# Other places on the DMA queue for mixer weights, conditioning refills and residual rows, and other steps for the casts

## The diff under test

Seven things move; the number of bytes and the products stay as they were. The mixer weights K and the rotary table `cs` are asked for at step 19 of the first products, before at output steps 7 and 10. O0 is asked for at step 3 of the next job's first products, before at output step 11. Q moves from output step 7 to 8, Y from 9 to 11. The refills of the conditioning buffers are asked for two steps later. Residual loads and stores are asked for one step later. The casts of K, O0 and the whole of FFN 2 move, so that those of FFN 2 all stand in steps 2 to 20 of jobs 3 to 5 (22 and up are output steps).

```diff
-MIX_CASTS = {... (1, 17): "Y", (1, 32): "K", (2, 25): "O0", (3, 2): "O1"}
-CASTS = {3: (6, 11, 16, 21, 26, 31), 4: (3, 9, 15, 21, 27, 31), 5: (4, 10, 16, 22, 28)}
+MIX_CASTS = {... (1, 17): "Y", (1, 20): "K", (1, 32): "O0", (3, 2): "O1"}
+CASTS = {3: (5, 8, 11, 14, 17, 20), 4: (2, 6, 10, 13, 16, 19), 5: (2, 6, 10, 14, 18)}
...
             def mods(j, ph, s):
-                if (j, ph, s) in MOD_SUM and loaded[0] < len(pieces):
+                if ph == "o" and s < 2:
+                    ph, s = "g", s + NF
+                if (j, ph, s - 2) in MOD_SUM and loaded[0] < len(pieces):
                     load_mod(*pieces[loaded[0]])
...
                         for k in range(2, 4 * NBK[j - 1]):
-                            if ats[k - 2] == f - 1:
+                            if ats[k - 2] == f - 2:
                                 load_res(j - 1, k)
                         for k in range(4 * NBK[j - 1]):
-                            if ats[k] == f - 1:
+                            if ats[k] == f - 2:
                                 store_res(j - 1, k)
...
+                    if m is not None and f == 3:
+                        load_mw(m, "O0")
                     if m is not None and f == 17:
                         load_mw(m, "O1")
+                    if mn is not None and f == 19:
+                        load_mw(mn, "K")
+                        if mn == 0:
+                            SP.wait_ge(d_ropest, 32)
+                        else:
+                            SP.wait_ge(s_rope, 6 * 4 * mn)
+                        SP.dma_start(out=cs[:], in_=rope_d[:, :, mn * 128:(mn + 1) * 128]).then_inc(CS[mn][0], 16)
...
-                        elif k == 7:
+                        elif k == 8:
                             load_mw(mn, "Q")
-                            load_mw(mn, "K")
-                        elif k == 9:
+                        elif k == 11:
                             load_mw(mn, "Y")
-                        elif k == 10:
-                            if mn == 0:
-                                SP.wait_ge(d_ropest, 32)
-                            else:
-                                SP.wait_ge(s_rope, 6 * 4 * mn)
-                            SP.dma_start(out=cs[:], in_=rope_d[:, :, mn * 128:(mn + 1) * 128]).then_inc(CS[mn][0], 16)
-                        elif k == 11:
-                            load_mw(mn, "O0")
```

More of the change, by code:

```diff
@@ L127 @@
 FSQ = {1: {47: 0, 48: 1, 50: 2, 51: 3}, 2: {47: 0, 48: 1, 53: 2, 54: 3}}
-MIX_CASTS = {(1, 1): "F", (1, 5): "V", (1, 9): "G", (1, 13): "Q", (1, 17): "Y", (1, 32): "K", (2, 25): "O0", (3, 2): "O1"}
-CASTS = {3: (6, 11, 16, 21, 26, 31), 4: (3, 9, 15, 21, 27, 31), 5: (4, 10, 16, 22, 28)}
+MIX_CASTS = {(1, 1): "F", (1, 5): "V", (1, 9): "G", (1, 13): "Q", (1, 17): "Y", (1, 20): "K", (1, 32): "O0", (3, 2): "O1"}
+CASTS = {3: (5, 8, 11, 14, 17, 20), 4: (2, 6, 10, 13, 16, 19), 5: (2, 6, 10, 14, 18)}
 WHEN = {}
```

## The computation

```python
# D_MODEL 1024, BATCH 8, SEQ 4096, DEPTH 1, D_FF 2816, chunks of 64
c_act = jax.nn.silu(c)
mod = (c_act @ w_cond + b_cond)[:, None, :]                  # (B, 1, 9 * 1024)
sh1, sc1, gt1, sh2, sc2, gt2, sh3, sc3, gt3 = jnp.split(mod, 9, axis=-1)
h = _rmsnorm(x, norm_pre[0]) * (1.0 + sc1) + sh1             # FFN 1
y = _swiglu(h, ffn_w_in[0], ffn_w_out[0])                    # (silu(gate) * up) @ w_out
x = x + 0.5 * gt1 * _rmsnorm(y, norm_post[0])
h = _rmsnorm(x, norm_pre[1]) * (1.0 + sc2) + sh2             # token mixer
aq, ak, av, hq, hf, hi, hg = jnp.split(h @ w_mix_in, PROJ_OFFSETS, axis=-1)
aq, ak = rope(aq), rope(ak)                                  # 8 query heads, 2 key heads of 64
attn = sliding_window_attention(aq, ak, av, sinks)           # own chunk and two before it
rec = _hgrn2(hq, hf, hi, hg, lower_bound, gnorm_gain)        # gated recurrence, 4 heads of 128
y = jnp.concatenate([attn, rec], axis=-1) @ w_mix_out
x = x + gt2 * _rmsnorm(y, norm_post[1])
h = _rmsnorm(x, norm_pre[2]) * (1.0 + sc3) + sh3             # FFN 2
y = _swiglu(h, ffn_w_in[1], ffn_w_out[1])
x = x + 0.5 * gt3 * _rmsnorm(y, norm_post[2])
```

## Baseline

| what | before |
|---|---|
| time, three runs | median 2548.9 us (2539.51 to 2821.25) |
| profiled execution | 2540.5 us; span of core 6, the slowest: 2539.5 us |
| spans of cores 0 to 7 | 2511.8, 2536.6, 2538.8, 2513.0, 2535.0, 2508.7, 2539.5, 2513.6 us |
| granted clock of cores 0 to 7 | 0.996, 0.985, 0.985, 0.997, 0.991, 0.998, 0.991, 0.998 |
| busy, core 6 | PE 2425.4 us (96%), DVE 1387.9 us, ACT 927.1 us, POOL 206.6 us |
| DMA share, core 6 | 0.85 from 720 to 830 us, 0.84 from 1000 to 1200 us, 0.57 from 1400 to 1600 us |

### Profiler output for the unedited kernel

The page is one execution under the profiler, slowest core; times in us unless marked ns, Lnnn a source line. Parts: engine busy times, 40 slices in busy tenths (PEclk is TensorE's granted clock), DMA queues, the critical chain, the costliest instruction groups (busy, mean ns, idle before and its releaser), DMA issues.

```text
span 2539.5 us, 41538 instructions; the slowest of 8 cores (2508.7 to 2539.5 us)
## 1 busy us (share of the span) xinstructions
PE 2425.4 (96%) x13057; PEld 1163.9 (46%) x13314; DVE 1387.9 (55%) x2534; ACT 927.1 (37%) x1649; POOL 206.6 (8%) x292
## 2 busy tenths in 40 slices
PE   3999999999989999899999999999999999999998
PEld 2444444444434444444444444444444444444444
DVE  5564456445268368368368377386386485433343
ACT  2221321122434444444544445445444443322211
POOL 1000100000100100100100100100100101000000
PEclk9999999999989999999999999999999999999999
DMA  9898969659879899698776556656555555865653
GB/s 266 215 233 215 271 151 263 191 156 314 237 158 237 237 249 239 191 250 221 236 235 215 204 201 208 216 186 207 209 199 196 208 188 169 287 211 185 220 187 129
DMA packets 136306, 545.20 MB, mean 215 GB/s; under 512 B 16416, under 2 KB 18720, under 8 KB 123552
## 3 DMA queue, kind: packets, MB, share of 16 engines
q1 hardware_dynamic: 129328, 499.45, 60.0%
q0 software_dynamic: 6192, 43.00, 11.8%
q10 hardware_dynamic: 576, 0.09, 0.0%
HBM read 516.78 MB, written 94.37 MB: 241 GB/s over the span
## 4 chain that ended last, share of the span: by engine, by line
PE 84%; DMA 9%; DVE 3%; issue 2%; SPq 1%; ACT 1%; DVEq 0%; POOL 0%; ACTq 0%; POOLq 0%
PE psum_all L533 22%; PE psum_all L547 22%; PE psum_all L571 19%; PE psum_all L697 4%; PE psum_all L593 4%; PE psum_all L600 4%; DMA fw<-wf_s 2%; PE psum_all L609 2%; DMA cs<-rope_s 2%; DMA xre<-x 1%; PE psum_all L488 1%; DMA mw<-wm_s 1%; PE psum_all L611 1%; DMA xin<-x 1%; DMA xin<-x1s 1%
## 5 line engine op out<-in xcount | busy, mean ns | idle before, releaser
L533 PE MATMUL psum_all<-hF,fw 128*128 128x512 bf16 x2240 | 542.1, 382 | 17.0 <-ACT hF L869 6.3
L547 PE MATMUL psum_all<-hF,fw 128*128 128x512 bf16 x2234 | 540.7, 382 | 3.7 <-issue 1.3
L571 PE MATMUL psum_all<-fw,act 128*128 128x512 bf16 x2252 | 529.1, 381 | 15.7 <-DMA fw<-wf_s 6.4
L879 ACT ACTIVATE tg<-psum_all 128x512 f32<-128x512 f32 x352 | 209.7, 596 | 711.7 <-PE psum_all L533 695.9
L1122 DVE SCALAR_TENSOR_TENSOR tg<-tg,psum_all 128x512 f32<-128x512 f32 x352 | 240.7, 684 | 278.7 <-ACT tg L879 277.3
L571 PEld LDWEIGHTS psum_all<-fw,act 128*128 128x128 bf16 x2288 | 219.8, 98 | 276.3 <-issue 32.3
L533 PEld LDWEIGHTS psum_all<-hF,fw 128*128 128x128 bf16 x2288 | 219.2, 98 | 272.7 <-issue 30.3
L547 PEld LDWEIGHTS psum_all<-hF,fw 128*128 128x128 bf16 x2288 | 219.5, 99 | 258.9 <-issue 16.2
L1128 DVE SCALAR_TENSOR_TENSOR act<-tg,psum_all 128x512 bf16<-128x512 f32 x352 | 240.8, 684 | 74.9 <-PE psum_all L547 68.9
L1139 DVE TENSOR_TENSOR ob<-psum_all,G 128x512 f32<-128x512 f32 x112 | 74.8, 686 | 150.0 <-ACT tg L886 149.2
L600 PE MATMUL psum_all<-mw,hM 128*128 128x512 bf16 x496 | 121.8, 383 | 9.6 <-DMA mw<-wm_s 8.7
(11 more groups left out here) (157 smaller groups left out, 2395.6 us busy)
## 6 DMA issues: line engine op xcount, KB each, us to landing
fw<-wf_s SPq DMA_DIRECT2D x320, 512.0 KB, 6.4
mw<-wm_s SPq DMA_DIRECT2D x56, 1024.0 KB, 9.9
fwe<-wf_s SPq DMA_DIRECT2D x96, 512.0 KB, 4.3
stg<-w_cond SPq DMA_DIRECT2D x36, 1024.0 KB, 13.8
xre<-x SPq DMA_DIRECT2D x36, 512.0 KB, 11.4
wf_s<-w_ffn POOLq DMA_DIRECT2D x17, 1024.0 KB, 13.0
fw<-w_ffn POOLq DMA_DIRECT2D x32, 512.0 KB, 11.1
wf_s<-fw SPq DMA_DIRECT2D x32, 512.0 KB, 15.0
```

What stands on the lines that cost most here:

```text
L533: mt = P.matmul(bank(b), lhsT=w3[:, kk, 0:128], rhs=h[:, kk, :], start=(kk == 0), stop=(kk == 7))
L547: mt = P.matmul(bank(b + 1), lhsT=w3[:, kk, 128:256], rhs=h[:, kk, :], start=(kk == 0), stop=(kk == 7))
L571: mt = P.matmul(bank(tt), lhsT=acts[i][:, f, tt * 128:(tt + 1) * 128], rhs=wt[:, (f - f0) * 512:(f - f0 + 1) * 512], start=(f == 0), stop= ...
L879: A.activation(out=tg[(gi - 1) % 2][:], in_=bank(2 * (p % 2)), func=AF.Tanh, scale=0.5).then_inc(s_tanh, 1)
```

## Expected

TensorE was taken to bound the kernel, busy 96% of the span. From 2540 us it took 16 for attention and rotary waits, 6 for mixer weights and 5 for clock, added 7 of new waits: 2520 us, 2503 to 2545 in 8 cases of 10.

## Measured

Change in run time: +0.82%.

The changed kernel took 2567.9 us (median), the kernel before 2547.3 us, measured beside it. The ratio is 1.0082, with a 95% interval of 1.0056 to 1.0108: slower by 0.8%, where 2520 us had been forecast. Runs disturbed by a lower clock on a whole die are left out of all ratios here; they are in the medians, which are therefore not used to compare kernels.

A forecast was written before the change was run, and what follows sets the result against it.

The forecast's parts named there:

- the SyncE queue's wait ahead of the O0 load: First mixer blocks: up to 14.3 us behind the gate projection delays the mixer's input; moving O0 takes back 11.8 us.
- the waits for the rotated queries and keys: First mixer blocks, 720 to 1200 us: asking for the rotary table ahead of the waits takes back 4.4 us.
- most of those for mixer weights: First mixer blocks: with casts out of the output phases, V and G loads land sooner, taking back 6 of 8.7 us.
- The conditioning refills: SyncE queue: conditioning waits of 195.5 us shrink, but little of TensorE's idle time hangs on them.
- an estimate of 7 us of new waits: First products and output steps: closer casts and the Y load asked for two output steps later add 7 us.
- 16.2 us: First mixer blocks: 11.8 us for the attention output plus 4.4 us for rotated queries and keys, all taken back.
- The clock term: First window, 110 us at granted clock 0.94: 6.6 us lost, of which 5 come back with the first stall.
- The floor: Whole kernel: cores that escaped the first stall took 2509 to 2514 us, taken as near the floor.
- The rival: First products: packed casts delay weights, Y lands late in eight blocks, 4 us each, clock falling: about 2565 us; no separate chance.

## Looking back

### Why the prediction was wrong

The forecast was 2520 us, a gain, with a range of 2503 to 2545 us; measured were 2567.9 us, a loss of 0.8%.

**Main cause.** Seventeen casts, each writing 1 MB, were put so close together that GpSimd's DMA queue was busy for most of the first products of jobs 3 to 5. Before, one was issued every 31.5 us on average, from 750.6 to 1254.4 us; in the changed kernel they come in groups of six, six and five, 17 to 21 us apart on average inside a group. From 720 to 830 us the queue took 48.0% of the DMA engines' time, before the change 29.2%. The FFN's weight pieces then landed in 17.4 us instead of 8.9 us, and TensorE of the profiled core waited 45.8 us for them instead of 6.4 us. These 39.4 us, less the 24.9 us of older waits that went, make 14.5 of the 19.3 us by which that core's span grew.

The casts moved alone, in the kernel before, gave a ratio of 1.0098 (1.0062 to 1.0134), as much as the whole change with 1.0082. Halving the casts' bytes at the same steps (half the weights were left uncast, and FFN 2 read those of FFN 1) turned 1.0082 into 0.9898 (0.9882 to 0.9915), so the bytes carry the cost. Packing them beside the second products, somewhat more closely still, gave 1.0105 (1.0088 to 1.0122), so it is the density and not the place beside the first products. The size of the effect depends on what it is added to. It is about 1% in the kernel before. With the other moves made, putting only the casts of FFN 2 back took 1.0082 to 1.0041, two intervals that overlap, and a weight piece of the profiled core from 17.4 to 12.7 us: a part of the loss stayed with the other moves.

The Trainium skill, page "DMA: Bandwidth & Descriptors", section "SWDGE vs HWDGE vs iDMA", says that a cast within a transfer must be issued from GpSimd and that those transfers use the same 16 engines as SyncE's. The trace agrees on the second point: the two queues' shares add up to 98.1% of the same 16 engines while both were loaded.

Waits of TensorE from 480 to 1200 us, in us: the lowest and the highest sum of a core among the eight of each profiled execution:

| kernel | for FFN weights | for mixer weights | for the attention output | ratio |
|---|---|---|---|---|
| before | 1.2 to 6.4 | 0.9 to 10.4 | 0 to 11.8 | 1 |
| changed | 31.5 to 45.8 | 0 | 0 | 1.0082 |
| changed, old casts of FFN 2 | 6.1 to 17.3 | 1.2 to 9.5 | 0 | 1.0041 |
| the same, residual transfers as before | 10.1 to 20.9 | 1.0 to 10.5 | 0 | 1.0050 |
| before, new casts of FFN 2 | 21.8 to 30.5 | 0 | 0 to 18.8 | 1.0098 |
| before, O0 moved | 0.2 to 14.7 | 1.8 to 10.6 | 0 | 1.0007 |
| changed, half casts | 2.6 to 7.2 | 0 | 0 | 0.9898 |
| changed, dense casts beside second products | 14.6 to 25.8 | 19.5 to 27.5 | 0 to 8.7 | 1.0105 |

**What was right.** The forecast said that the SyncE queue's wait ahead of the O0 load held up the mixer's input and with it the attention output; with O0 moved alone the wait for the attention output is gone on all cores. It also took back the waits for the rotated queries and keys, 4.4 us, and most of those for mixer weights, 8.7 us, and both are gone in the changed kernel. The wait for mixer weights follows the casts, as forecast: it is gone in every run with all casts of FFN 2 beside first products, also in the kernel before with only these casts moved. The wait for the rotated queries and keys is gone there too, so it did not need the rotary table's new place. The conditioning refills cost the SyncE queue time, but TensorE almost none: the wait on them fell from 195.5 to 56.6 us, while TensorE's wait for the sums stayed at 16.0 and 15.9 us.

**The step that failed.** For the closer casts and the later Y load stood "an estimate of 7 us of new waits", with no row behind it; FFN weights alone brought 45.8 - 6.4 = 39.4 us on the profiled core. The DMA share there, 0.85, may have looked like room. But in the kernel before a cast of that stretch landed in 13.4 us (median), and the new steps put six casts there, not four: 6 x 13.4 = 80 of 110 us. In the changed kernel they took 15.0 us each, 90 of the 110 us. Nothing in that product needed the result.

**A wait removed was counted as time won.** The forecast took back 16.2 us for the waits on the attention output and the rotated keys. Taking away the wait ahead of O0 alone gained nothing (1.0007, 0.9967 to 1.0046): on the core that was then slowest 19.1 us of waits for FFN weights stood where the same core had 5.8 us before. The pieces of FFN weights landed in 11.1 to 16.0 us from 720 to 830 us, by core, before in 6.4 to 9.4 us, though the casts stood at their old steps; that the queue's pause had kept transfers apart fits this, but was not tested by itself. With all moves made except those of FFN 2's casts, the kernel was slower, 1.0041 (1.0011 to 1.0071). The later residual stores do not explain that: with them as early as before it was 1.0050 (1.0027 to 1.0073). Which of the remaining moves cost it, the earlier casts of K and O0 among them, was not separated and stays open.

**The clock term was too large.** The forecast turned a granted clock of 0.94 over 110 us into 6.6 us lost and took 5 us back. The chain of work of the kernel before, after the 11.8 us wait for the attention output (start, length, what), shows what that stall cost TensorE behind it:

```profile
734.06 3.53 PE psum_all L547 x8
737.59 0.43 PE psum_all L667 x4
738.02 2.08 PE psum_all L533 x8
740.09 1.73 PE psum_all L547 x8
```

Eight products take 1.73 us at the full clock, 2.4 GHz. The first eight took 3.53 us, about the rate of the lower level, 1.2 GHz, the next eight 2.08 us: 1.80 + 0.35 us, with the four small ones (0.22 us at full clock) 2.4 us in all. The rest of the low-clock time fell into the wait itself and cost nothing a second time: of the 20 us windows from 720 to 820 us only the first, which holds the wait, is below 1.00, at 0.66. In the changed kernel the clock did not recover either: 0.94 and 0.95 in the first two windows.

**The floor was misplaced.** The forecast took the 2509 to 2514 us of four cores as near the floor. These cores had merely escaped the wait for the attention output and most of that for mixer weights. In the changed kernel every core waited 31.5 us and more for FFN weights, and the four quickest ended 28 to 30 us later than the four quickest before. With half the cast bytes all eight ended between 2496.2 and 2510.2 us, seven of them below that floor.

**The rival.** The way to a slower time that had been named, packed casts delaying the first products' weights with late Y loads on top, 2565 us, had the right mechanism in its first half. The second half did not come: no wait for mixer weights is left on any core of the changed kernel. That its 2565 us lies close to the 2567.9 us is therefore partly luck. It had no chance of its own: 2565 us is within 2% of the kernel before, which had 0.92, but outside the range of 2503 to 2545 us.

### What to carry to other kernels

Before transfers are moved, multiply each one's landing time by their number in the new stretch: if the product comes near the length of the stretch (here 80 of 110 us), that queue hardly pauses, and the other loads on the same engines land late. Look at the share by queue, not at the sum: here a share of 0.85, 0.29 of it casts, was not 0.15 of room. A wait that vanishes is not yet time won: here its removal alone gained nothing, so try the one move alone first.

### What the hardware showed that was not expected

The casts took far more of the DMA engines per megabyte written than the loads: from 720 to 830 us of the changed kernel 0.480 x 110 us = 52.8 us for 6.82 MB, 7.7 us per MB, against 0.501 x 110 us = 55.1 us for 15.74 MB, 3.5 us per MB. A cast reads f32, twice what it writes, so per MB read the gap is small, an estimate of 3.9 against 3.5 us, but what counts for the other loads is the engines' time.

From 720 to 830 us of the changed kernel the two queues shared the engines' time nearly equally (48.0% and 50.1%), though the one moved 319 packets and the other 4100.

The mean granted clock of a stretch overstated what a stall cost. Around the longest wait of the changed kernel, 12.8 us, the 20 us window reads 0.66:

```profile
980.00:1000.00 20.00, 8.33 (x48) 3.89 (x49) 4.01 (x8) 1.65 (x3) 0.00 (x0) 0.66 0.92 207
```

but in its chain of work mainly the first eight products after the wait were slow, at about half rate, 3.57 us where eight later ones took 1.73 us:

```profile
991.67 3.57 PE psum_all L533 x8
995.24 0.54 PE psum_all L642 x16
995.77 1.73 PE psum_all L593 x8
```
